# Bidirectional gated DeltaNet encoder layer on eight cores: the low part of a weight tile written over its raw tile, in rings of three and five slots

## The chip, the cores and the metric

One Trainium2 chip, all 8 cores, each with its own 256 of the 2048 tokens as output. The time is device microseconds of the slowest core. The kernel before: median 1128.69 us of 3 runs (1123.98 to 1145.1). All kernels compute in float32; a product of two float32 matrices is made of three TensorE passes over high and low parts.

## The reference, cut to what matters

```
h = rmsnorm(x, norm_w)                                   # x (1, 2048, 1024)
proj = h @ w_in                                          # w_in (1024, 6176): u_p | z_p | q | k | v | z_d | logits
y_pool = pool_mixer(u_p, pool_w, pool_scale) * silu(z_p) # windows of 2, 4, 8, 16 tokens
q, k, v = split(silu(conv5(qkv)))                        # depthwise, centred, 5 taps; 8 heads of 128
# per direction and head, over chunks: gates g, beta from the logits, decay = exp(gc_i - gc_j)
lmat = strict_lower((k * beta) @ k.T * decay)
tinv = inverse(eye + lmat)                               # T: triangular substitution
u, w = tinv @ (v * beta), tinv @ (k * beta * exp(gc))
v_new = u - w @ state
o = (q * exp(gc)) @ state + (q @ k.T * decay) @ v_new
state = state * exp(g_last) + (k * exp(g_last - gc)).T @ v_new
# forward and backward directions summed, rmsnorm per head, * silu(z_d)
y = concat([y_pool, y_dn]) @ w_out
out = rmsnorm(x + y)
```

## The kernel before

Every core repeats the projection of k and v for the seven blocks of 256 tokens that are not its own, and runs the scan over them, so that no core waits for another. The work has four stages.

**Units and tiles.** The projection is cut into 160 *units*: one weight tile of 128 output columns (w_tiles, 128 x 1024 in float32, 512 KB) times one block of tokens, 24 matmuls (L248: eight slices of the contraction, three passes each). A tile serves one to four units; `plan` lists 88 tiles, numbered 0 to 87. The first stage has units 0 to 63 (tiles 0 to 23), the stage beside the scan units 64 to 135 (tiles 24 to 63), the last scan stage (stage_own) units 136 to 159 (tiles 64 to 87, one unit each). The output stage multiplies by w_out.

**A tile's way.** SyncE's queue loads the raw tile into w_raw (load_weight, L235). ScalarE (ACT) copies its high part into w_hi (split_weight_high, L221), GpSimd subtracts that from the raw tile and writes w_lo (split_weight_low, L227), and TensorE multiplies with both. There is one w_raw up to tile 26, and two, taken in turn, from tile 27 on; w_hi and w_lo are rings of two (RING_FIRST) in the first stage and of three (RING) later. A load waits until the tile that had its w_raw before has been split by GpSimd (semaphore w_lo_done). Each load signals w_in0 or w_in1, one for each w_raw; unit_ps counts the units that TensorE has ended.

**When.** In the first stage, SyncE stores each unit's finished rows of k or v (kvq_rows, L373) two units late, and where a unit is its tile's last it then issues the load of the third tile on. In the two scan stages the programs of all engines are laid out in *steps*, one for each chunk of 128 tokens of the scan (-1 to 11 beside the scan, 12 to 17 in the last scan stage), and each step has 13 *places*, 0 to 12, at which the units' matmuls are laid in by the shares

```
SHARE = (8, 5, 5, 10, 5, 8, 8, 14, 8, 8, 16, 10, 22)
```

`spread` finds from these at which place each unit ends, and hands the list to every engine's program as `ends`; each calls fill(q) at place q. Where tile t ends (its last unit), ACT's fill evacuates the unit and splits the high part of tile t+3, GpSimd's splits its low part, and SyncE's issues the load of tile t+5:

```
if LAST_UNIT[t] == u and t + RING + 2 < len(TILES):
    load_weight(sp, a, sh, t + RING + 2)
```

In the later steps the tiles end at these places (46@3 is tile 46 at place 3). Step 7: 46@3, 47@8, 48@10, 49@12. Step 8: 50@1, 51@5, 52@7, 53@10, 54@12. Step 9: 55@0, 56@7, 57@11. Step 11: 61@4, 62@10, 63@12. Step 12: 64@3, 65@7, 66@10, 67@12. Step 13: 68@0, 69@4, 70@7, 71@10, 72@12. Step 14: 73@1, 74@5, 75@8, 76@10, 77@12. Step 15: 78@3, 79@8, 80@11. Step 16: 81@2, 82@7, 83@11. Step 17: 84@0, 85@6, 86@10, 87@12.

**The scan's own chain.** Within step n the engines work for chunk n, for the inverse T of chunk n+1, and for the decay matrix of chunk n+2:

- DVE makes L (sc_lt, L1351) from TensorE's k k^T and the decay matrix sc_dmat, and packs it (sc_lt_pack, L1307).
- SyncE writes L to DRAM (l_rows, L905) and reads its 16 x 16 diagonal blocks back in another shape (sc_l_blocks, L913).
- GpSimd inverts the blocks by substitution (invert_blocks, L1405 to L1417, with L1413 and L1415 as its inner pair), ending with sc_x_blocks (t_ready). Places 4 to 7 of its fill lie inside it. Behind it GpSimd masks the next sc_dmat (L1441).
- SyncE, which waits for t_ready behind its place 9, writes the blocks (t_rows L947, x_rows L949), waits for these, and reads them back (sc_tm L954, sc_x_odd L958). Its places 10 to 12 stand behind these.
- TensorE joins the blocks to the whole T in the next step, reading sc_tm, sc_x_odd and sc_lt_pack (L1036), and ends chunk n with the scan's products (L995, L997).
- ACT makes the exponentials of sc_dmat (L1262, eight of them in two lanes of four heads) behind its place 12.

ACT also finishes each unit of k, v and q beside the scan: silu (L1587), and for k and q the square (be_sq, L1595), of which TensorE takes the sums over a head (L1656) in places 0 and 1 of the next step.

## Time and profile before

| | |
|---|---|
| median of 3 runs | 1128.69 us (1123.98 to 1145.1) |
| profiled execution | 1124.73 us |
| its span, slowest core (5) | 1122.9 us; the cores 1101.7 to 1122.9 |
| granted TensorE clock of the cores | 0.941 to 0.951 |
| TensorE matmul | 971.3 us busy, 86% |
| VectorE (DVE) | 755.5 us, 67% |
| ScalarE (ACT) | 639.4 us, 57% |
| GpSimd (POOL) | 502.7 us, 45% |
| HBM read and written | 115.23 and 36.99 MB, 136 GB/s |

The profile is that of core 5, which ended last. A busy share is an average over four stages: an engine may be the bound in one place at 50% and be waited for by nobody in another at 90%. SP stands for SyncE, whose queue issues most DMAs in its program's order; SPq in a row is an instruction of that queue.

### The profile page before, as it was taken

Reading aid. Unit: us, or ns where it says so; the run is one execution under the profiler, and the core shown is the slowest. Engines: PE = TensorE matmul, PEld = TensorE weight load, DVE = VectorE, ACT = ScalarE, POOL = GpSimd, SP = SyncE. Lnnn points to the kernel's source line nnn. Section 1 sums busy time; section 2 is a strip of 40 time slices with the busy share of each in tenths; the row PEclk is TensorE's granted clock in tenths of the full one; section 3 lists DMA queues with packets and bytes.
Section 4 is the critical chain, followed back from the end, with each engine's and each line's share of the span. In section 5 each row is a group of like instructions: output and inputs, shape, how many; then the busy total and the mean of one; then the engine's idle time right before and its main releaser. Section 6 shows DMA issues by size and latency. Waiting matters only on the chain. (4 is left out here: it accounts for less than half of the span.)

```text
span 1122.9 us, 21970 instructions; the slowest of 8 cores (1101.7 to 1122.9 us)
## 1 busy us (share of the span) xinstructions
PE 971.3 (86%) x8110; PEld 906.3 (81%) x8110; DVE 755.5 (67%) x1488; ACT 639.4 (57%) x1440; POOL 502.7 (45%) x713
## 2 busy tenths in 40 slices
PE   2799799979786998999999898988778988899887
PEld 1688688879785997988999897888778877889765
DVE  3889878789744577887777595687845453553584
ACT  4677677337454565666777576576535544434662
POOL 2344444111247543675366457445726656651010
PEclk9899989989977898999999998999979998899899
DMA  6644333222364455445653565565464465532562
GB/s 187 173 121 137 110 86 90 77 71 81 88 155 117 135 163 142 133 132 149 170 155 93 171 193 150 159 176 135 116 205 129 129 198 130 147 112 70 169 222 96
DMA packets 176138, 153.66 MB, mean 137 GB/s; under 512 B 56080, under 2 KB 143520, under 8 KB 175008
## 3 DMA queue, kind: packets, MB, share of 16 engines
q1 hardware_dynamic: 150128, 138.23, 43.3%
q10 hardware_dynamic: 25904, 14.03, 4.1%
q8 instruction: 65, 1.06, 0.4%
q14 instruction: 41, 0.34, 0.1%
HBM read 115.23 MB, written 36.99 MB: 136 GB/s over the span
## 5 line engine op out<-in xcount | busy, mean ns | idle before, releaser
L227 POOL TENSOR_TENSOR w_lo<-w_raw,w_hi 128x1024 fp32r<-128x1024 f32 x88 | 214.5, 2440 | 345.1 <-ACT w_hi L221 343.5
L268 DVE SCALAR_TENSOR_TENSOR be_acc<-own_raw,vecs_sb,be_acc 128x256 f32<-128x256 f32 x288 | 214.9, 750 | 31.4 <-ACT be_acc L256 23.6
L268 DVE SCALAR_TENSOR_TENSOR fi_acc<-fi_row,vecs_sb,fi_acc 128x256 f32<-128x256 f32 x256 | 177.8, 705 | 35.5 <-ACT fi_acc L256 28.4
L248 PE MATMUL bank<-fi_x_hi,w_hi 128*128 128x260 f32 x512 | 153.1, 299 | 3.7 <-POOL fi_x_lo L540 3.4
L248 PE MATMUL bank<-fi_x_hi,w_lo 128*128 128x260 f32 x512 | 148.7, 290 | 0.0
L248 PE MATMUL bank<-fi_x_lo,w_hi 128*128 128x260 f32 x512 | 148.6, 290 | 0.0
L248 PE MATMUL bank<-x_late_hi,w_hi 128*128 128x260 f32 x384 | 116.6, 304 | 18.9 <-POOL w_lo L227 10.5
L221 ACT ACTIVATE w_hi<-w_raw 128x1024 fp32r<-128x1024 f32 x88 | 93.7, 1064 | 53.2 <-DMA w_raw<-in_w_tiles 53.2
L248 PE MATMUL bank<-x_own_hi,w_hi 128*128 128x272 f32 (+1 forms) x384 | 115.8, 302 | 7.8 <-POOL w_lo L227 7.8
L248 PE MATMUL bank<-x_own_lo,w_hi 128*128 128x272 f32 (+1 forms) x384 | 115.6, 301 | 0.0
L248 PE MATMUL bank<-x_late_lo,w_hi 128*128 128x260 f32 x384 | 114.9, 299 | 0.0
L248 PE MATMUL bank<-x_late_hi,w_lo 128*128 128x260 f32 x384 | 114.9, 299 | 0.0
L248 PE MATMUL bank<-x_own_hi,w_lo 128*128 128x272 f32 (+1 forms) x384 | 114.7, 299 | 0.0
L248 PEld LDWEIGHTS bank<-fi_x_hi,w_hi 128*128 128x128 f32 x512 | 101.2, 198 | 4.9 <-issue 4.2
L248 PEld LDWEIGHTS bank<-fi_x_lo,w_hi 128*128 128x128 f32 x512 | 101.1, 197 | 0.2
L248 PEld LDWEIGHTS bank<-fi_x_hi,w_lo 128*128 128x128 f32 x512 | 100.7, 197 | 0.0
L248 PEld LDWEIGHTS bank<-x_late_hi,w_hi 128*128 128x128 f32 x384 | 76.6, 199 | 20.8 <-POOL w_lo L227 11.0
L1415 POOL TENSOR_TENSOR sc_t_blocks<-sc_t_blocks,sc_product 64x14 f32<-64x14 f32 (+6 forms) x252 | 77.6, 308 | 19.7
L1413 POOL TENSOR_TENSOR sc_product<-sc_l_blocks,sc_t_blocks 64x14 f32<-64x14 f32 (+6 forms) x252 | 74.2, 294 | 18.7
L248 PEld LDWEIGHTS bank<-x_own_hi,w_hi 128*128 128x128 f32 x384 | 73.9, 192 | 10.0 <-POOL w_lo L227 8.7
L1405 POOL TENSOR_SCALAR sc_t_blocks<-sc_l_blocks 64x256 f32<-64x256 f32 x18 | 20.2, 1122 | 128.5 <-DMA sc_l_blocks<-l_rows 128.5
L248 PEld LDWEIGHTS bank<-x_late_lo,w_hi 128*128 128x128 f32 x384 | 76.3, 199 | 1.1
(236 smaller groups left out, 2287.5 us busy)
## 6 DMA issues: line engine op xcount, KB each, us to landing
w_raw<-in_w_tiles SPq DMA_DIRECT2D x88, 512.0 KB, 4.3
sc_k<-kvq_rows SPq DMA_DIRECT2D x36, 256.0 KB, 4.3
sc_dmat<-gc_rows SPq DMA_DIRECT2D x36, 256.0 KB, 5.8
l_rows<-sc_lt SPq DMA_DIRECT2D x36, 256.0 KB, 5.3
sc_tm<-t_rows SPq DMA_DIRECT2D x36, 256.0 KB, 4.7
sc_v<-kvq_rows SPq DMA_DIRECT2D x36, 256.0 KB, 6.6
kvq_rows<-be_acc ACTq DMA_DIRECT2D x69, 128.0 KB, 3.4
kvq_rows<-fi_acc SPq DMA_DIRECT2D x64, 128.0 KB, 3.4
```

What stands on the lines that cost most here:

```text
L221: act.activation(sh.w_hi[weight_slot(t)][:, :, :], sh.w_raw[raw_slot(t)][:, :, :], ACT.Copy).then_inc(sh.w_hi_done, 1)
L227: pool.tensor_tensor(sh.w_lo[weight_slot(t)][:, :, :], sh.w_raw[raw_slot(t)][:, :, :], sh.w_hi[weight_slot(t)][:, :, :].bitcast(F32), ALU. ...
L248: last = pe.matmul(bank[:, 0:width], w[:, k, :], v[:, k, part], start=(m == 0), stop=(m == 3 * KT - 1))
L268: dve.scalar_tensor_tensor(acc, row[:, at + tap:at + tap + OWN], sh.conv(x.block, tap, CONV_TILE[x.kind] + x.h), acc, ALU.mult, ALU.add).t ...
L1405: chained(pool.tensor_scalar(t[:, :, :], l_turned[:, :, :].rearrange("q s c -> q c s"), -1.0, None, ALU.mult))
L1413: chained(pool.tensor_tensor(product, l_turned[:, s, s + 1:SUB].unsqueeze(2).broadcast_to(shape), t[:, s, 0:s].unsqueeze(1).broadcast_to(s ...
L1415: chained(pool.tensor_tensor(t[:, s + 1:SUB, 0:s], t[:, s + 1:SUB, 0:s], product, ALU.subtract))
```

## The change

The low part is written over the raw tile it is made from, so raw and low are one ring: three slots (LOW_FIRST) in the first stage and five (LOW) later. w_hi keeps its rings of two and three, so the tiles' memory is the same: 1 + 2 + 2 before and 2 + 3 after in the first stage, 2 + 3 + 3 before and 3 + 5 after later. A load now waits until TensorE has ended the last unit of the tile that had the slot (unit_ps), and for the load two before it (w_in of the same parity), not for GpSimd. In the first stage the load stands ahead of the store of the unit before last and still carries the third tile on. In the scan stages it stands at the same places as before, and carries tile t+4 where it carried t+5; at the start of the stage beside the scan tiles 27 and 28 are issued as before, tile 24's end carries no load, and tile 29's stands at the end of tile 25. The splits stand where they stood.

```
@@ helpers @@
-RING_FIRST, RING = 2, 3
+RING_FIRST, RING = 2, 3
+LOW_FIRST, LOW = 3, 5
...
-def raw_slot(t):
-    ahead = N_TILES_FIRST + RING_FIRST
-    return 0 if t <= ahead else (t - ahead) % 2
...
+def low_slot(t):
+    return t % LOW_FIRST if t < N_TILES_FIRST else (t - N_TILES_FIRST) % LOW
...
+def low_ring(nc, sh, scope, slots):
+    for n in slots:
+        with nc.sbuf_tensor(f"w_raw{n}", [P, KT, P], F32) as raw:
+            sh.w_raw.append(raw)
+        sh.w_lo.append(scope.enter_context(nc.sbuf_tensor(f"w_lo{n}", [P, KT, P], F32R)))
...
 def split_weight_high(act, sh, t):
-    act.wait_ge(sh.w_in[raw_slot(t)], (len(RAW_BEFORE[t]) + 1) * 16)
+    act.wait_ge(sh.w_in[t % 2], (t // 2 + 1) * 16)
...
 def split_weight_low(pool, sh, t):
     pool.wait_ge(sh.w_hi_done, t + 1)
-    pool.tensor_tensor(sh.w_lo[weight_slot(t)][:, :, :], sh.w_raw[raw_slot(t)][:, :, :], sh.w_hi[weight_slot(t)][:, :, :].bitcast(F32),
+    pool.tensor_tensor(sh.w_lo[low_slot(t)][:, :, :], raw_weight(sh, t), sh.w_hi[weight_slot(t)][:, :, :].bitcast(F32),
                        ALU.subtract).then_inc(sh.w_lo_done, 1)

 def load_weight(sp, a, sh, t):
-    if RAW_BEFORE[t]:
-        sp.wait_ge(sh.w_lo_done, RAW_BEFORE[t][-1] + 1)
-    sp.dma_start(sh.w_raw[raw_slot(t)][:, :, :], a["w_tiles"][TILES[t], :, :, :]).then_inc(sh.w_in[raw_slot(t)], 16)
+    if t >= 2:
+        sp.wait_ge(sh.w_in[t % 2], t // 2 * 16)
+    if LAST_IN_LOW[t] is not None:
+        sp.wait_ge(sh.unit_ps, LAST_UNIT[LAST_IN_LOW[t]] + 1)
+    sp.dma_start(raw_weight(sh, t), a["w_tiles"][TILES[t], :, :, :]).then_inc(sh.w_in[t % 2], 16)
@@ first stage, SyncE @@
                     for u in units:
+                        if LAST_UNIT[UNITS[u].tile] == u and u + 1 < N_FIRST:
+                            load_weight(sp, a, sh, UNITS[u].tile + LOW_FIRST)
                         if u >= 2:
                             store(u - 2)
-                        if LAST_UNIT[UNITS[u].tile] == u and u + 1 < N_FIRST:
-                            load_weight(sp, a, sh, UNITS[u].tile + RING_FIRST + 1)
@@ stage beside the scan, SyncE @@
-                for t in (N_TILES_FIRST + RING, N_TILES_FIRST + RING + 1):
+                for t in range(N_TILES_FIRST + LOW_FIRST, N_TILES_FIRST + LOW):
                     load_weight(sp, a, sh, t)
...
-                            if LAST_UNIT[t] == u and t + RING + 2 < len(TILES):
-                                load_weight(sp, a, sh, t + RING + 2)
+                            if LAST_UNIT[t] == u and t > N_TILES_FIRST and t + LOW - 1 < len(TILES):
+                                load_weight(sp, a, sh, t + LOW - 1)
@@ last scan stage, SyncE @@
-                            if t + RING + 2 < len(TILES):
-                                load_weight(sp, a, sh, t + RING + 2)
+                            if t + LOW - 1 < len(TILES):
+                                load_weight(sp, a, sh, t + LOW - 1)
```

**SyncE, places 5 to 12 of step 8.** The loads at places 5 and 7 stand ahead of t_rows, those at 10 and 12 behind sc_x_odd. Before, the four carry tiles 56, 57, 58 and 59:

```order
L930 DMA sc_dmat<-gc_rows 128x512 [waits sc_lt_done] x2
L235 DMA w_raw<-in_w_tiles 128x1024 [waits w_lo_done] x2
L947 DMA t_rows<-sc_t_blocks 32x16x16 [waits sc_tm_in_1,sc_tm_in_0,sc_t_ready]
L947 DMA t_rows<-sc_t_blocks 32x16x16
L949 DMA x_rows<-sc_x_blocks 32x16x16
L954 DMA sc_tm_0<-t_rows 128x4x128 [waits sc_turn_ps,sc_t_stored]
L958 DMA sc_x_odd<-x_rows 64x4x128 [waits sc_join_ps]
L954 DMA sc_tm_1<-t_rows 128x4x128 [waits sc_turn_ps]
L958 DMA sc_x_odd<-x_rows 64x4x128 [waits sc_join_ps]
L235 DMA w_raw<-in_w_tiles 128x1024 [waits w_lo_done] x2
L900 DMA sc_v<-kvq_rows 128x512 [waits sc_vT_ps] x2
```

After, the same four stand there and carry tiles 55, 56, 57 and 58:

```order
L945 DMA sc_dmat<-gc_rows 128x512 [waits sc_lt_done] x2
L250 DMA w_raw<-in_w_tiles 128x1024 [waits unit_ps,w_in1]
L250 DMA w_raw<-in_w_tiles 128x1024 [waits unit_ps,w_in0]
L962 DMA t_rows<-sc_t_blocks 32x16x16 [waits sc_tm_in_1,sc_tm_in_0,sc_t_ready]
L962 DMA t_rows<-sc_t_blocks 32x16x16
L964 DMA x_rows<-sc_x_blocks 32x16x16
L969 DMA sc_tm_0<-t_rows 128x4x128 [waits sc_turn_ps,sc_t_stored]
L973 DMA sc_x_odd<-x_rows 64x4x128 [waits sc_join_ps]
L969 DMA sc_tm_1<-t_rows 128x4x128 [waits sc_turn_ps]
L973 DMA sc_x_odd<-x_rows 64x4x128 [waits sc_join_ps]
L250 DMA w_raw<-in_w_tiles 128x1024 [waits unit_ps,w_in1]
L250 DMA w_raw<-in_w_tiles 128x1024 [waits unit_ps,w_in0]
```

What moved is which tile each load carries, and what it waits for.

**ACT, place 12 of step 8**, before; the order is the same after. The split of tile 57 (the w_hi row, at the end of tile 54) stands ahead of the silu and square of a finished unit and of the exponentials of sc_dmat:

```order
L1574 ACTIVATE own_raw<-bank 128x272 [waits tap,unit_ps]
L256 ACTIVATE be_acc<-bank,vecs_sb 128x256 [waits be_sq_done,be_rev_done,be_stored4]
L221 ACTIVATE w_hi<-w_raw 128x1024 [waits unit_ps,w_in1]
L1587 ACTIVATE be_acc<-be_acc 128x256 [waits tap]
L1595 ACTIVATE be_sq<-be_acc 128x256 [waits be_sums_done,be_silu_done]
L1600 ACTIVATE own_raw<-be_acc 128x256 [waits be_rev_stored1]
L1532 DMA kvq_rows<-be_acc 128x2x128 [waits be_silu_done]
L1537 DMA kvq_rows<-own_raw 128x2x128 [waits be_rev_done]
L1262 ACT_TABLE_LOAD
L1262 ACTIVATE sc_dmat<-sc_dmat,tables 128x128 [waits sc_arg_done]
```

Nothing moved here; what changes is how early the load of that tile is issued.

**SyncE, first stage, from the load of tile 5 to the one of tile 6.** Before, a load stands behind the store of the unit before last:

```order
L373 DMA kvq_rows<-fi_acc 128x2x128 [waits fi_silu_done] x2
L235 DMA w_raw<-in_w_tiles 128x1024 [waits w_lo_done]
L373 DMA kvq_rows<-fi_acc 128x2x128 [waits fi_silu_done]
L369 DMA fi_x_raw<-in_x_state 128x2080 [waits fi_logits_t_ps,fi_x_ready]
L373 DMA kvq_rows<-fi_acc 128x2x128 [waits fi_silu_done]
L235 DMA w_raw<-in_w_tiles 128x1024 [waits w_lo_done]
```

After:

```order
L388 DMA kvq_rows<-fi_acc 128x2x128 [waits fi_silu_done] x2
L250 DMA w_raw<-in_w_tiles 128x1024 [waits unit_ps,w_in1]
L388 DMA kvq_rows<-fi_acc 128x2x128 [waits fi_silu_done] x2
L384 DMA fi_x_raw<-in_x_state 128x2080 [waits fi_logits_t_ps,fi_x_ready]
L250 DMA w_raw<-in_w_tiles 128x1024 [waits unit_ps,w_in0]
```

Each load moved ahead of one store of kvq_rows, and its wait went from GpSimd to TensorE.

## Rows read from the trace of the kernel before

**Rows 1.** Waits of PE and ACT: line, waited for: us in total, times, longest us.

```profile
ACT w_hi L221 <- DMA w_raw<-in_w_tiles: 53.2, 19, 8.3
...
PE bank L1036 <- DMA sc_x_odd<-x_rows: 20.8, 8, 4.1
```

**Rows 2.** Waits of SyncE's own queue, same columns.

```profile
SPq L235 <- POOL w_lo L227: 427.7, 67, 17.0
```

**Rows 3.** The one load of w_raw issued between 684 and 686 us.

```profile
DMA to landing us min/median/max: 3.2/3.2/3.2
```

**Rows 4.** The two loads of w_raw between 655 and 656.3 us, behind sc_x_odd.

```profile
DMA to landing us min/median/max: 5.8/6.4/6.9
```

**Rows 5.** Costliest groups, GpSimd: xcount | busy us, mean ns | idle before, releaser.

```profile
L227 POOL TENSOR_TENSOR w_lo<-w_raw,w_hi 128x1024 fp32r<-128x1024 f32 x88 | 214.5, 2440 | 345.1 <-ACT w_hi L221 343.5
...
L1415 POOL TENSOR_TENSOR sc_t_blocks<-sc_t_blocks,sc_product 64x14 f32<-64x14 f32 (+6 forms) x252 | 77.6, 308 | 19.7
L1413 POOL TENSOR_TENSOR sc_product<-sc_l_blocks,sc_t_blocks 64x14 f32<-64x14 f32 (+6 forms) x252 | 74.2, 294 | 18.7
```

**Rows 6.** Timeline of GpSimd: start us, us, line, out<-in xcount.

```profile
421.20 0.61 POOL L1417 COPY sc_x_blocks<-sc_t_blocks 32x256 f32<-32x256 f32 x1
```

**Rows 7.** Timeline of SyncE's queue at seven places, same columns.

```profile
427.78 0.89 SPq L947 DMA_DIRECT2D t_rows<-sc_t_blocks  x2
...
654.62 0.67 SPq L958 DMA_DIRECT2D sc_x_odd<-x_rows  x1
...
694.97 0.58 SPq L958 DMA_DIRECT2D sc_x_odd<-x_rows  x1
...
810.71 0.58 SPq L958 DMA_DIRECT2D sc_x_odd<-x_rows  x1
...
868.00 0.98 SPq L905 DMA_DIRECT2D l_rows<-sc_lt  x2
...
898.51 0.59 SPq L958 DMA_DIRECT2D sc_x_odd<-x_rows  x1
...
1015.18 0.58 SPq L958 DMA_DIRECT2D sc_x_odd<-x_rows  x1
```

**Rows 8.** Timeline of DVE at two places.

```profile
437.69 0.49 DVE L1307 COPY sc_lt_pack<-sc_lt 128x256 f32<-128x256 f32 x2
...
659.26 2.15 DVE L1351 SCALAR_TENSOR_TENSOR sc_lt<-bank,tables,sc_dmat 128x128 f32<-128x128 f32 x8
```

**Rows 9.** Timeline of PE; in brackets the idle time before and what ended it.

```profile
350.79 1.37 PE L1656 MATMUL bank<-consts_sb,be_sq 128*128 128x1 f32 x8 [2.42 <-ACT be_sq L1595]
...
364.07 1.12 PE L1036 MATMUL bank<-sc_tm,sc_lt_pack 128*64 128x64 f32 x16 [4.13 <-DMA sc_x_odd<-x_rows]
...
441.26 1.02 PE L1036 MATMUL bank<-sc_tm,sc_lt_pack 128*64 128x64 f32 x14 [3.75 <-DMA sc_x_odd<-x_rows]
...
695.97 3.41 PE L1656 MATMUL bank<-consts_sb,be_sq 128*128 128x1 f32 x16
...
782.30 0.69 PE L1036 MATMUL bank<-sc_tm,sc_lt_pack 128*64 128x64 f32 x16 [2.32 <-DMA sc_x_odd<-x_rows]
...
905.50 0.69 PE L1036 MATMUL bank<-sc_tm,sc_lt_pack 128*64 128x64 f32 x16
...
1021.32 0.38 PE L995 MATMUL bank<-sc_state,sc_qs 128*128 128x128 f32 x2
```

**Rows 10.** Timeline of ACT, same columns.

```profile
344.61 1.06 ACT L221 ACTIVATE w_hi<-w_raw 128x1024 fp32r<-128x1024 f32 x1 [7.85 <-DMA w_raw<-in_w_tiles]
...
653.71 0.42 ACT L1595 ACTIVATE be_sq<-be_acc 128x256 f32<-128x256 f32 x1
...
702.86 1.06 ACT L221 ACTIVATE w_hi<-w_raw 128x1024 fp32r<-128x1024 f32 x1 [8.30 <-DMA w_raw<-in_w_tiles]
...
815.76 1.28 ACT L1262 ACT_TABLE_LOAD   x1
817.05 2.46 ACT L1262 ACTIVATE sc_dmat<-sc_dmat,tables 128x128 f32<-128x128 f32 x8
```

More of the change, by code:

```diff
@@ L156 @@
 RING_FIRST, RING = 2, 3
-assert N_TILES_FIRST % RING_FIRST == 0
+LOW_FIRST, LOW = 3, 5
+assert N_TILES_FIRST % RING_FIRST == 0 and N_TILES_FIRST % LOW_FIRST == 0
 def weight_slot(t):
     return t % RING_FIRST if t < N_TILES_FIRST else (t - N_TILES_FIRST) % RING
-def raw_slot(t):
-    ahead = N_TILES_FIRST + RING_FIRST
-    return 0 if t <= ahead else (t - ahead) % 2
-RAW_BEFORE = [[b for b in range(t) if raw_slot(b) == raw_slot(t)] for t in range(len(TILES))]
-LAST_IN_SLOT = {t: max([b for b in range(t) if weight_slot(b) == weight_slot(t)], default=None) for t in range(len(TILES))}
+def low_slot(t):
+    return t % LOW_FIRST if t < N_TILES_FIRST else (t - N_TILES_FIRST) % LOW
+LAST_IN_SLOT, LAST_IN_LOW = ({t: max([b for b in range(t) if slot(b) == slot(t)], default=None) for t in range(len(TILES))}
+                             for slot in (weight_slot, low_slot))
 SQUARED = [u for u in range(N_FIRST, N_BESIDE) if UNITS[u].kind in "kq"]
@@ L213, in x_parts, with raw_weight @@
         return hi[:, :, at:at + BW], lo[:, :, at:at + BW]
+def low_ring(nc, sh, scope, slots):
[3 more added lines that the diff above has]
+        sh.w_lo.append(scope.enter_context(nc.sbuf_tensor(f"w_lo{n}", [P, KT, P], F32R)))
+def raw_weight(sh, t):
+    return sh.w_raw[low_slot(t)][:, :, :]
 def split_weight_high(act, sh, t):
-    act.wait_ge(sh.w_in[raw_slot(t)], (len(RAW_BEFORE[t]) + 1) * 16)
+    act.wait_ge(sh.w_in[t % 2], (t // 2 + 1) * 16)
     if LAST_IN_SLOT[t] is not None:
         act.wait_ge(sh.unit_ps, LAST_UNIT[LAST_IN_SLOT[t]] + 1)
-    act.activation(sh.w_hi[weight_slot(t)][:, :, :], sh.w_raw[raw_slot(t)][:, :, :], ACT.Copy).then_inc(sh.w_hi_done, 1)
+    act.activation(sh.w_hi[weight_slot(t)][:, :, :], raw_weight(sh, t), ACT.Copy).then_inc(sh.w_hi_done, 1)
 def split_weight_low(pool, sh, t):
     pool.wait_ge(sh.w_hi_done, t + 1)
-    pool.tensor_tensor(sh.w_lo[weight_slot(t)][:, :, :], sh.w_raw[raw_slot(t)][:, :, :], sh.w_hi[weight_slot(t)][:, :, :].bitcast(F32),
+    pool.tensor_tensor(sh.w_lo[low_slot(t)][:, :, :], raw_weight(sh, t), sh.w_hi[weight_slot(t)][:, :, :].bitcast(F32),
                        ALU.subtract).then_inc(sh.w_lo_done, 1)
 def load_weight(sp, a, sh, t):
-    if RAW_BEFORE[t]:
-        sp.wait_ge(sh.w_lo_done, RAW_BEFORE[t][-1] + 1)
-    sp.dma_start(sh.w_raw[raw_slot(t)][:, :, :], a["w_tiles"][TILES[t], :, :, :]).then_inc(sh.w_in[raw_slot(t)], 16)
+    if t >= 2:
[3 more added lines that the diff above has]
+    sp.dma_start(raw_weight(sh, t), a["w_tiles"][TILES[t], :, :, :]).then_inc(sh.w_in[t % 2], 16)
 def multiply_unit(pe, sh, u, bank, m0, m1):
@@ L243, in multiply_unit @@
     width = part.stop - part.start
-    w_hi, w_lo = sh.w_hi[weight_slot(x.tile)], sh.w_lo[weight_slot(x.tile)]
+    w_hi, w_lo = sh.w_hi[weight_slot(x.tile)], sh.w_lo[low_slot(x.tile)]
     for m in range(m0, m1):
@@ L411, in _ @@
                 store(N_FIRST - 1)
-                load_weight(sp, a, sh, N_TILES_FIRST + RING_FIRST)
+                load_weight(sp, a, sh, N_TILES_FIRST + LOW_FIRST - 1)
                 for n in range(NACC):
@@ L2176, in build @@
             sh.w_in = [sem(f"w_in{n}") for n in range(2)]
-            sh.w_raw = [wb("w_raw0", [P, KT, P])]
-            sh.w_hi = [wb(f"w_hi{n}", [P, KT, P], F32R) for n in range(2)]
-            sh.w_lo = [wb(f"w_lo{n}", [P, KT, P], F32R) for n in range(2)]
+            sh.w_hi = [wb(f"w_hi{n}", [P, KT, P], F32R) for n in range(RING_FIRST)]
+            sh.w_raw, sh.w_lo = [], []
+            low_ring(nc, sh, weights, range(LOW_FIRST))
             stage_first(nc, a, sh)
             with ExitStack() as scope:
-                for parts, name in ((sh.w_hi, "hi"), (sh.w_lo, "lo")):
-                    parts.append(scope.enter_context(nc.sbuf_tensor(f"w_{name}{RING - 1}", [P, KT, P], F32R)))
-                sh.w_raw.append(scope.enter_context(nc.sbuf_tensor("w_raw1", [P, KT, P], F32)))
+                sh.w_hi.append(scope.enter_context(nc.sbuf_tensor(f"w_hi{RING - 1}", [P, KT, P], F32R)))
+                low_ring(nc, sh, scope, range(LOW_FIRST, LOW))
                 sc = Scan(nc, sh, scope)
```

## The prediction, made before the changed kernel was run

> **What bounds the kernel now.** I read the waits first. TensorE has no large single releaser: eight waits for sc_x_odd make 20.8 us, and ACT sits 53.2 us before w_hi until a raw tile lands [rows 1]. SP's own queue is where the change bites: 67 waits, 427.7 us, for a low part before it may load the next raw tile [rows 2]. SP is in order, so whatever stands behind such a load is held too. One case: GpSimd finishes the blocks of T at 421.81 [rows 6], but SP issues t_rows at 427.78 [rows 7], 6.0 us later, because a load in front of it waits for a low part that GpSimd computes behind those very blocks. TensorE then waits 3.75 us for sc_x_odd, until 441.26 [rows 9]. So the kernel is a loop per scan step: L on DVE, l_rows and back by DMA, GpSimd's substitution, t_rows and x_odd by DMA, TensorE; the weight tiles are threaded through the same three in-order queues.
>
> **The change, part by part.**
>
> *SP is freed.* Its wait becomes one on a unit that TensorE ended a tile ago, always met sooner than a low part of a later tile. Three TensorE waits for x_odd (4.13, 3.75, 2.32 us, 10.2 together) follow steps in which SP stood behind a low part [rows 9]. What is late next is sc_lt_pack, ready at 438.2 [rows 8] against 441.26, so the middle one gives 2.7 and not 3.75. The sum lies between 0 and 10.2; I take 7, by that row.
>
> *Tile 29's load* no longer waits for GpSimd. ACT waited 7.85 us for it [rows 10], and 2.42 us of TensorE's wait for be_sq followed [rows 9]. Between 0 and 2.4; I take 2.4. Gains: 9.4 us.
>
> *One tile less of lead.* This is what the diff does not advertise. The load at the end of tile t now carries t+4 instead of t+5; ACT wants it at the end of t+1. Where tile t ends in places 10 to 12 of a step, the load stands behind t_rows, x_rows, tm and x_odd, which wait for GpSimd. Before, that slot held a tile wanted two tile ends on; now one wanted at the next end, which in steps 7, 8, 11, 12, 13 and 14 lies in the same step (tiles 52, 57, 66, 70, 75, 80). So these loads do not wait for TensorE alone: they wait for GpSimd's T.
>
> How long such a load takes: one alone landed in 3.2 us [rows 3]; the pair right behind x_odd took 5.8 and 6.9, 6.4 in the middle [rows 4]. I take 6.4 and keep both ends. The Trainium skill bears on this (DMA: Bandwidth & Descriptors, "Queues, rings and completion order"): on each DMA engine the descriptors of one issuer are consumed in ring order. By this the bytes of tm and x_odd stand in front of the tile, and the two rows agree. The same page fits a fixed part plus bytes over bandwidth in "Anatomy of one DMA"; by that every load would take the time of the lone one, which is the second rival.
>
> Queued behind w_hi on ACT are the silu and be_sq of a unit (0.42 us for be_sq, and for the silu of the same shape as much), a copy, a table load (1.28), and the eight exponentials of dmat (2.46, so 1.23 for the first lane), which DVE needs for L [rows 10]. TensorE waits for be_sq, DVE for the exponentials, SP for L.
>
> Tile 52: x_odd is issued by 655.29 [rows 7], less the low part that held it, 2.4 [rows 5], makes 652.9; plus 6.4 and the split's 1.06 is 660.4. be_sq starts at 660.8 against 653.71 [rows 10]. The first exponentials end 3.3 us later, 664.1, and L starts there instead of at 659.26 [rows 8]: the scan is 4.9 us later.
>
> Tile 57, next step: x_odd is out at 695.55 [rows 7]; 6.4 + 1.06 + 0.84 gives be_sq at 703.9. TensorE started the sums at 695.97, since tile 57 had been split well before, and ACT's long wait of 8.30 us was for tile 58, behind be_sq [rows 9, 10]. That is 7.9 us on top of 4.9: **12.8 us** at this point, with tile 52's own stall of TensorE inside it.
>
> Tile 66, the last split before the stage ends: 811.29 + 6.4 + 1.06 = 818.8; behind it 2.1 us of silu and copies, table 1.28, exponentials 2.46, so ACT ends at 824.6 instead of 819.51 [rows 7, 10]. The barrier waits for it: **5.1 us**.
>
> Last scan stage: l_rows at 868.00 came right behind a held load, so it gains one low part, 2.4 [rows 5, 7]. The next x_odd is out at 899.1 - 2.4 = 896.7; + 6.4 + 1.06 (tile 75) + 1.23 + 2.15 (L) + 0.5 (pack) = 908.0, where TensorE used lt_pack at 905.50 [rows 8, 9]: 2.5 us. Tiles 70 and 80 repeat the sum with about nothing to add. Tile 87 stands behind x_odd (out at 1015.8) and in front of the scan's Z on ACT: + 6.4 + 1.06 + 1.1 = 1024.3 against 1021.32 [rows 7, 9]: 3.0. Together **5.5 us**.
>
> Tiles 46, 54 and 55 come late in the middle of a step, by less than a landing; 0 to 3 us, I take 1, since ACT has pauses there.
>
> *First stage.* A load now stands in front of the store of the unit before last, and waits for the unit just ended. The store is behind it by up to one unit, and four buffers cover that. No wait of TensorE there for a low part is in the rows, so 0; -2 to +2 as bounds.
>
> *Writing over the raw tile.* Same instruction, same size. In place L1415 takes 308 ns, its partner L1413, not in place, 294 for the same shapes [rows 5]. If that held for the 2440 ns split it would be 0.1 us each, off the path except in some ten cases: 0 to 1 us. I take 0.
>
> Sum: -9.4 + 12.8 + 5.1 + 5.5 + 1 = +15.0 us. Added to the profiled execution's own 1124.73 us: 1139.7, **1140 us**. That execution is 4 us below the median of 1128.69 and 0.75 above the fastest run, so I take it as the ordinary one; against the median it is +1.0%.
>
> **The rivals.**
>
> *A. SP's freedom is all that counts* (faster). ACT is busy 57% of the time; if its later splits are absorbed by its pauses, the 9.4 us stay, and the last stage adds a few from l_rows: 1124.7 - 10 = 1114 us. For it: the 8.30 us wait for tile 58 left no TensorE gap of its size. Against it: that wait stood behind be_sq and the exponentials, tile 57's will stand before them.
>
> *B. The loads land like the lone one* (no change). At 3.2 us in place of 6.4 each of the five splits that carry the sum is 3.2 earlier; 15.0 - 5 x 3.2 = -1: 1124 us, up to 1128 where a few don't count. Against it: rows 4.
>
> *C. The loop closes* (slower). A late split delays L, so T, so the x_odd transfers, so the next split. In steps 11 to 14 and at tile 87 nothing then recovers between them, as I let it in the last stage. Its price is one full lateness (5 us, as for tile 52) for each of tiles 70, 75, 80 instead of my 2.5 in all, and no gain at x_odd: 1139.7 + 12.5 + 7 = 1159 us. It decides from the point where GpSimd, not TensorE, sets the step: T ready later than TensorE's place 10.
>
> *D. The change doesn't do what it says*: SP stays bound by its waits for T and L, the loads come when they came. That is B's time, and counted there.
>
> **How the numbers follow.** Forecast 0.50 (1132 to 1150), A 0.15 (1106 to 1120), B 0.15 (1121 to 1130), C 0.20 (1150 to 1168). The range leaves out A's lower half and C's upper half: 1114 to 1159. A measurement of this kernel can tell 2% from no change, 22 us: 1106 and 1151. Slower by over 2%: C and a little of the forecast, 0.25. Faster: A's edge, 0.04. Same: 0.71. All my ends come from core 5; the others have it in common that these tiles are the late ones.
>
> **What would show it.** SP's 427.7 us of waits for POOL go, and its waits for T (L947) and L grow. ACT's wait for w_raw grows from 53 to 80 us or more, with single waits of 8 to 15 before tiles 52, 57, 66, 75 and 80. TensorE has a new gap before the sums (L1656) near 655 and 700, and the stage gap at 807 grows by about 5. x_odd's 20.8 us shrink to some 12. I am wrong if ACT's wait grows and TensorE's gaps do not (A), or if loads behind x_odd land in under 4 us (B).

## The result, and the profile after

The changed kernel takes 1126.39 us (median of 20 runs) against 1121.07 us for the kernel before in the same runs: 1.0045 of it, 95% interval 1.0026 to 1.0064. That is 5 us slower, where 15 us were forecast (1140 us, in a range from 1132 to 1150). The direction came out right by luck: the freed SyncE and the lost tile of lead cancel (e2 below has both and is level with the kernel before), and what makes the kernel slower is a loss in the first stage that the sum had at 0. The ratios here and below leave out executions in which the cores of one die took longer at a lower granted clock, and compare each kernel with the one before on the same chip.

Waits of the changed kernel on core 5, the core of [rows 1] (line, waited for: us in total, times, longest us), and SyncE's own, with the row of its wait for T before:

```profile
ACT w_hi L234 <- DMA w_raw<-in_w_tiles: 45.4, 13, 7.0
...
PE bank L1051 <- DVE sc_lt_pack L1322: 12.8, 9, 4.3
...
PE bank L1671 <- ACT be_sq L1610: 9.7, 3, 5.3
...
PE bank L1051 <- DMA sc_x_odd<-x_rows: 7.4, 2, 6.0
```

```profile
SPq L962 <- POOL sc_x_blocks L1432: 261.8, 18, 19.6
SPq L388 <- ACT fi_acc L485: 136.7, 50, 9.5
SPq L920 <- DVE sc_lt L1366: 116.2, 34, 12.3
SPq L249 <- PE bank L263: 81.6, 21, 8.9
```

```profile
SPq L947 <- POOL sc_x_blocks L1417: 58.0, 11, 8.7
```

SyncE's 427.7 us behind GpSimd's low parts [rows 2] are gone; it waits for T (L962), for L (L920) and for TensorE (L249) instead. Of the 81.6 us for TensorE 76.9 lie in the first stage and 4.7, two waits, beside and in the last scan stage, so that SyncE is in the main bound by T there. TensorE's wait for sc_x_odd fell from 20.8 us [rows 1] to 7.4, and its waits for be_sq and for the packed L grew: in the mean over the cores from 2.6 to 12.0 us and from 6.5 to 12.0. ACT's wait for raw tiles, which the prediction had at 80 us or more with single waits of 8 to 15, is 45.4 us with 7.0 as the longest on this core, and hardly moved in the mean over the cores (49.6 before, 51.7 after). The kernel before also had a wait that the rows ahead of the prediction leave out:

```profile
PE bank L248 <- POOL w_lo L227: 18.7, 7, 5.5
```

After, TensorE's waits for w_lo from unit 63 on are 3.5 us in the mean over the cores, where they were 16.8. The first of the two predicted stalls, tile 52, and the second, tile 57 (timelines of ACT, of TensorE, and of SyncE for the second):

```profile
643.31 1.06 ACT L234 ACTIVATE w_hi<-w_raw 128x1024 fp32r<-128x1024 f32 x1 [4.33 <-DMA w_raw<-in_w_tiles]
...
644.71 0.42 ACT L1610 ACTIVATE be_sq<-be_acc 128x256 f32<-128x256 f32 x1
...
688.50 1.06 ACT L234 ACTIVATE w_hi<-w_raw 128x1024 fp32r<-128x1024 f32 x1 [6.72 <-DMA w_raw<-in_w_tiles]
...
689.90 0.42 ACT L1610 ACTIVATE be_sq<-be_acc 128x256 f32<-128x256 f32 x1
```

```profile
645.17 3.57 PE L1671 MATMUL bank<-consts_sb,be_sq 128*128 128x1 f32 x16 [2.96 <-ACT be_sq L1610]
...
690.37 3.57 PE L1671 MATMUL bank<-consts_sb,be_sq 128*128 128x1 f32 x16 [5.35 <-ACT be_sq L1610]
```

```profile
682.82 0.59 SPq L973 DMA_DIRECT2D sc_x_odd<-x_rows  x1
683.50 1.00 SPq L250 DMA_DIRECT2D w_raw<-in_w_tiles  x2
```

The load of tile 57 stands right behind sc_x_odd, lands 5.0 us later, and the split, be_sq and TensorE follow in a chain: 5.35 us of TensorE idle where [rows 9] had a sum at 695.97 without a wait.

One core is a poor gauge here: core 5 of the kernel before was 8.5 us slower than the next. So the table takes, for each run's profile, the time at which ACT takes a unit out of PSUM, less the same in the kernel before, in the mean over eight cores (us; for e7 over cores 4 to 7 in both). Each line is one execution; the first two are the same kernel taken twice, and differ by up to 1.8 us. Unit 44 lies late in the first stage, 68 at the start of the stage beside the scan, 112 ahead of tile 52's stall and 120 behind tile 57's, 135 ends that stage, 159 ends the last scan stage.

| run | unit 44 | 68 | 100 | 112 | 120 | 135 | 148 | 159 |
|---|---|---|---|---|---|---|---|---|
| changed | 5.4 | 5.6 | -3.6 | -0.7 | 6.7 | 3.3 | 10.6 | 5.2 |
| e1, the changed kernel again | 5.2 | 4.6 | -3.7 | -1.4 | 5.4 | 2.2 | 9.2 | 3.4 |
| e2, first stage old | 0.7 | -0.3 | -9.7 | -7.7 | -1.9 | -5.4 | 1.2 | -4.6 |
| e4, e2 with five tiles of lead | 1.5 | 1.4 | -7.3 | -7.9 | -13.8 | -15.6 | -21.6 | -31.1 |
| e5, five tiles, SyncE bound | 0.4 | 2.1 | 2.2 | 1.4 | 1.1 | 1.1 | 0.4 | 0.3 |
| e6, four tiles, SyncE bound | -0.1 | -0.4 | 3.8 | 9.4 | 20.5 | 18.3 | 40.4 | 43.6 |
| e7, four tiles, ahead of T | 1.3 | 0.8 | -10.8 | -11.4 | -16.8 | -17.3 | -18.3 | -29.2 |
| e11, five tiles, last stage alone | 0.7 | 0.5 | -9.2 | -7.5 | -0.7 | -4.1 | -7.8 | -15.5 |

The first line has four moves: 5.4 us lost in the first stage, 9.2 won up to unit 100, 10.3 lost up to unit 120, and then ups and downs that end at +5.

### The profile page after: what moved, and what is told of

Its sections match the earlier page's. It is cut to its first block and busy times, and to the rows that moved or that the text cites. A ratio compares the mean times of both kernels' runs of the same rounds, so it can differ in the third digit from the quotient of the medians.

```text
span 1124.8 us, 22053 instructions; the slowest of 8 cores (1109.8 to 1124.8 us)
## 1 busy us (share of the span) xinstructions
PE 976.0 (87%) x8110; PEld 911.5 (81%) x8110; DVE 748.0 (67%) x1488; ACT 638.3 (57%) x1440; POOL 512.9 (46%) x713
## 5 line engine op out<-in xcount | busy, mean ns | idle before, releaser
L240 POOL TENSOR_TENSOR w_lo<-w_raw,w_hi 128x1024 fp32r<-128x1024 f32 x88 | 217.1, 2467 | 381.5 <-ACT w_hi L234 380.3
L283 DVE SCALAR_TENSOR_TENSOR be_acc<-own_raw,vecs_sb,be_acc 128x256 f32<-128x256 f32 x288 | 199.4, 696 | 32.5 <-ACT be_acc L271 24.8
L283 DVE SCALAR_TENSOR_TENSOR fi_acc<-fi_row,vecs_sb,fi_acc 128x256 f32<-128x256 f32 x256 | 181.5, 720 | 19.8 <-ACT fi_acc L271 12.8
L263 PE MATMUL bank<-x_late_hi,w_hi 128*128 128x260 f32 x384 | 115.0, 299 | 11.9 <-PEq L370 8.4
L1430 POOL TENSOR_TENSOR sc_t_blocks<-sc_t_blocks,sc_product 64x14 f32<-64x14 f32 (+6 forms) x252 | 81.3, 323 | 19.7
L1428 POOL TENSOR_TENSOR sc_product<-sc_l_blocks,sc_t_blocks 64x14 f32<-64x14 f32 (+6 forms) x252 | 77.7, 308 | 18.7
L263 PEld LDWEIGHTS bank<-x_late_hi,w_lo 128*128 128x128 f32 x384 | 75.4, 196 | 0.3
```

Of the source, the lines that this page charges most:

```text
L240: pool.tensor_tensor(sh.w_lo[low_slot(t)][:, :, :], raw_weight(sh, t), sh.w_hi[weight_slot(t)][:, :, :].bitcast(F32), ALU.subtract).then_i ...
L263: last = pe.matmul(bank[:, 0:width], w[:, k, :], v[:, k, part], start=(m == 0), stop=(m == 3 * KT - 1))
L283: dve.scalar_tensor_tensor(acc, row[:, at + tap:at + tap + OWN], sh.conv(x.block, tap, CONV_TILE[x.kind] + x.h), acc, ALU.mult, ALU.add).t ...
L1428: chained(pool.tensor_tensor(product, l_turned[:, s, s + 1:SUB].unsqueeze(2).broadcast_to(shape), t[:, s, 0:s].unsqueeze(1).broadcast_to(s ...
L1430: chained(pool.tensor_tensor(t[:, s + 1:SUB, 0:s], t[:, s + 1:SUB, 0:s], product, ALU.subtract))
```

## The experiments

### A square: the lead of a load, and what SyncE waits for

The changed kernel again, beside the others.

> The changed kernel itself, as the mark for the runs beside it. The 20 timed runs put it at 1.0045 of the kernel before; the same is expected here, 1.002 to 1.007. In the mean over the eight cores its first stage (to the evacuation of unit 63) should again end 5 us later than before, units 64 to 100 win about 9 us back, and units 100 to 120 lose about 10.

Measured: 1.0041 (1.0026 to 1.0057); the end of unit 63 is 5.2 us later than before, units 64 to 100 win 8.9 back, units 100 to 120 lose 9.1.

The first stage's loads as before (e2), and the scan stages with five tiles of lead (e3), and both (e4). The edits:

```
     # e2: first stage, the load behind the store, and in load_weight
+    if 1 <= t <= N_TILES_FIRST + 2:
+        sp.wait_ge(sh.w_lo_done, t)
     # e3: the two scan stages
-    load_weight(sp, a, sh, t + LOW - 1)
+    load_weight(sp, a, sh, t + LOW)
```

> The first stage's loads as before (behind the store, each also waiting for GpSimd's split of the tile ahead), the ring of three and all later stages as changed. Theory: the first stage lost 5 us because raw tiles come earlier, GpSimd's subtractions then start while DVE still convolves, and DVE's operation is held until the subtraction ends (0.48 us becomes 2.5 or 4.8); then this run regains about 5 us: 1.000 of before (0.997 to 1.002). Rival: writing over the raw tile makes the split slow, or the loss is chance of the clock; then nothing is regained, 1.0045. Second rival: the slots, not the waits, matter; also 1.0045.

> In the two scan stages the load at the end of tile t carries t+5 again; it waits for TensorE's end of tile t, whose slot it takes. Five slots allow that. First stage as changed. Theory (one tile of lead is what units 100 to 120 pay for): TensorE's 9 us of waits for be_sq near the ends of steps 8 and 9 go, 7 to 9 us less than the changed kernel: 0.997 of before (0.994 to 1.000). Rival: SyncE now waits for TensorE at each tile's end, t_rows and sc_x_odd behind it come late again, and the gain is eaten: 1.003 to 1.008.

> Both of the last two edits. If both theories hold their gains add up: 5 + 8 us under the changed kernel, 0.993 of before (0.989 to 0.996). If only the first stage's holds, 1.000; if only the lead's, 0.997.

Measured: e2 0.9996 (0.9965 to 1.0028), e3 0.9807 (0.9766 to 0.9848), e4 0.9764 (0.9741 to 0.9788). The first stage's old loads give its 5 us back, as expected. The tile of lead is worth 26 us and not 7 to 9, so both expectations that count on it missed: the waits that it takes away are more than the two be_sq ones on which they rested. That an in-order queue which now waits for TensorE at each tile's end would eat the gain is refuted. The two other corners bind SyncE to GpSimd's splits again, at the same places as before:

```
     # e5 (five tiles); e6 (four tiles) has + 4 in place of + 3, and t in place of t - 1
+    elif t > N_TILES_FIRST + 3:
+        sp.wait_ge(sh.w_lo_done, t - 1)
```

> Everything as in the kernel before but where the low part is written: first stage's loads as before, tile t+5 at the end of tile t, and each load waits for GpSimd's split as before; slots three and five. This is the corner of a square (lead of five or four tiles, loads bound to GpSimd or free) that should equal the kernel before: 1.000 (0.997 to 1.003). Rival: writing over the raw tile costs something by itself, 0.1 us for each of 88 splits or more: 1.003 to 1.008.

> First stage as before; the loads of the scan stages carry t+4 and wait for GpSimd as the same places did before. The other three corners: bound, five tiles 1.000; free, five tiles 0.976; free, four tiles 1.000. Theory that the two effects add up: the loss of a tile of lead costs 25 to 28 us here too, 1.022 to 1.026. Rival: they overlap (a queue that is held anyway loses less by a late load): 1.008 to 1.015.

Measured: e5 0.9991 (0.9951 to 1.003), e6 1.0361 (1.0307 to 1.0416). Writing over the raw tile costs nothing that can be measured (the interval leaves room for 3 us): e5's subtraction takes 2429 ns in the mean, 2440 in [rows 5]. The square, all with the first stage as before:

| | five tiles of lead | four tiles |
|---|---|---|
| SyncE bound to GpSimd's split | 0.999 | 1.036 |
| SyncE free | 0.976 | 1.000 |

Freeing SyncE is worth 2.3% with five tiles and 3.6% with four, the tile of lead 2.4% free and 3.7% bound. They do not add up, and both expectations of e6 missed, theory and rival: a late load costs more, and not less, on a bound queue. ACT's and TensorE's waits on core 5 of e6, and then the same of e4:

```profile
ACT w_hi L234 <- DMA w_raw<-in_w_tiles: 147.7, 37, 14.8
...
PE bank L1675 <- ACT be_sq L1614: 29.1, 4, 16.2
```

```profile
ACT w_hi L234 <- DMA w_raw<-in_w_tiles: 25.2, 12, 3.8
...
PE bank L265 <- POOL w_lo L240: 7.1, 4, 2.6
PE bank L1053 <- DMA sc_x_odd<-x_rows: 4.8, 2, 3.4
PE bank L1673 <- ACT be_sq L1612: 3.6, 2, 3.1
```

### Which loads pay for the lost lead

```
     # e7: a tile end in places 10 to 12; the tile before it has ended by place 9
+    if q >= 10 and placed.get(t - 1, (-1, 0)) < (i, 10):
+        at[i, 9].append(t + LOW - 1)
+    else:
+        at[place].append(t + LOW - 1)
```

> First stage as before, lead of four tiles, loads free; but the load of a tile end in places 10 to 12 is issued at place 9, ahead of SyncE's wait for GpSimd's T, wherever the tile before has ended by then. Theory (the loss of lead costs by the loads that stand behind t_rows and sc_x_odd and are wanted in the same step, and by nothing else): nearly all of the 25 to 28 us come back, 0.978 of before (0.974 to 0.984). Rival: every load is late by one tile end and all of them pay a little: a third to a half comes back, 0.986 to 0.992.

Measured, from three executions: 0.9743 (0.9686 to 0.9801). With four tiles of lead, moving these loads ahead of SyncE's wait for T gives back what the fifth tile would, within the interval. The prediction's mechanism is shown: the loads behind t_rows and sc_x_odd pay. That the rest pay nothing is not shown to better than the interval's 0.6%.

```
     # e11: last scan stage only; tile 68 at its start
+    load_weight(sp, a, sh, UNITS[N_BESIDE].tile + LOW - 1)
...
-    load_weight(sp, a, sh, t + LOW - 1)
+    load_weight(sp, a, sh, t + LOW)
```

> First stage as before; lead of four tiles beside the scan, five in the last scan stage only (tile 68 is loaded at its start). From the unit times of the runs with four and five tiles, the last stage holds 15 of the 27 us that the lost tile costs, where the prediction put 5.5; theory: this run is 15 us under the one with four tiles throughout, 0.986 of before (0.983 to 0.990). Rival: the last stage's loss is a sequel of the late tiles beside the scan and stays: 0.995 to 1.000.

Measured: 0.9888 (0.987 to 0.9905), and from unit 135 to 159 the table has -11.4 us where e2 has +0.8. So 12 us of the lost tile's cost lie in the last scan stage and are its own, not a sequel of the late tiles beside the scan.

### What the first stage lost

```
     # e9: GpSimd, first stage (e13: (u + 1) in place of u)
+    pool.wait_ge(sh.tap, u * N_TAPS)
     split_weight_low(pool, sh, UNITS[u].tile + 2)
     # e14, e15: t < N_TILES_FIRST, and multiply_unit takes w_hi for w_lo there
-    pool.tensor_tensor(sh.w_lo[low_slot(t)][:, :, :], ...
+    pool.tensor_tensor(sh.w_lo[low_slot(t)][:, 0:1, :], ...
```

The old order alone (e8) and the old wait alone (e10), one execution each:

> The changed kernel, but in the first stage the load stands behind the store again; it still waits for TensorE, not for GpSimd. Read in the profile, as the end of unit 63 in the mean over the cores: changed 5.3 us later than before, first stage all old 0.7. Theory (the freed wait brings the raw tile early, and with it the subtraction into DVE's work): the order alone changes nothing, 4.5 to 6 us. Rival: the store that stands behind the load is what costs (a buffer comes free late): 0 to 1.5 us.

> The changed kernel, in the first stage with GpSimd's wait back but the load still ahead of the store. Read as the end of unit 63 in the mean over the cores against before: the theory that the wait's time is all that counts gives 0 to 2 us; the rival that the order counts gives 4 us or more.

Measured: e8 ends unit 63 7.1 us later than before, e10 21.2 us. Of e8's 7.1 us 5.6 are there at unit 44. Between units 44 and 63 TensorE has no gap in any of these runs and takes 54.8 us in the kernel before and in the changed one, at a granted clock of 1.00; e8 takes 56.3 there at 0.96, e16 (below) 57.7 at 0.91, e13 59.1 at 0.87. So where these differ, unit 44 is the fairer mark. The order alone gives nothing back. The wait alone, with the load still ahead of the store, is far worse than either; its rival had "4 us or more", but nothing of this size. ACT's waits of this run between 50 and 190 us on core 1 have a row that the changed kernel lacks there:

```profile
ACT fi_acc L273 <- DMA kvq_rows<-fi_acc: 18.8, 7, 3.8
```

The store stands behind a load that waits for GpSimd, and ACT cannot write the next unit into fi_acc until it has left. With the old order beside it (e2) the same wait is harmless.

> The changed kernel with one wait more: in the first stage GpSimd's subtraction for a tile waits until DVE has convolved the unit before the one that ends (the very unit whose silu ACT runs next). Loads stay early and wait for TensorE alone. Theory (the first stage's 5 us come from DVE being held by GpSimd's subtraction on the way to that silu): the end of unit 63 comes 0 to 2 us later than before in the mean, in place of 5.4, and the ratio is 1.000 (0.997 to 1.003). Rival (the early transfers themselves, or the store behind the load, cost): still 5 us and 1.004, or more by the added wait.

> Free loads, five tiles of lead, and the first stage with GpSimd behind the taps. If the first stage's cost is the collision, this matches the run with the old first stage and five tiles (0.976): 0.972 to 0.980. If it is not, it matches the run with the changed first stage: 0.981 to 0.985.

Measured: e9 1.0005 (0.9982 to 1.0027), but 7.7 us later at unit 31, as the changed kernel's 8.2, and 3.3 at 63; e12 0.9843 (0.9784 to 0.9902), 7.5 and 2.9 us later at the same units. e9's ratio is in its range, but neither came true in the part on the first stage, and e12 has the value of its "if it is not". The trace says why: at the place shown below, e9's subtraction is released by ACT's high part, as in the changed kernel, and not by DVE's taps. The added wait had been met, and DVE was held for as long, only in the next unit's operations: 13 taps take 12.64 us there. So the subtraction was put behind these too (e13), and, apart from that, nearly taken away (e14, e15: in the first stage these kernels leave out the product of the low part).

> As the run with the subtraction behind the taps, but behind the taps of the unit that just ended too, so that DVE has nothing at hand while GpSimd subtracts (until ACT evacuates the next unit). The run before this one held DVE for the same 2.5 and 4.8 us, only in the next unit's taps. Theory (DVE held by GpSimd is the cost): the end of unit 63 is 0 to 2 us later than before in the mean. Rival (early tiles or the order): 3 to 6 us; and TensorE, which gets the low part later, may add to it.

> In the first stage GpSimd subtracts one of the eight slices of a tile and TensorE takes w_hi in place of w_lo in all three passes (the same matmuls); later stages and all loads as changed. This leaves out the low part's product in the first stage. DVE is then held by a weight tile's subtraction for 0.3 us and not 2.4. Read as the end of unit 63 against its partner with the old loads. Theory (holding is the cost): the two end within 1.5 us of each other, and both earlier than the kernel before.

> The same with the first stage's loads as before (behind the store, waiting for GpSimd). Partner of the run with the new loads. Rival (the time at which tiles arrive costs by itself, whatever GpSimd does): this one's first stage ends 4 to 6 us earlier than its partner's, as with the full subtraction.

Measured, e13: 0.9952 (0.9907 to 0.9997), at unit 44 2.2 us earlier than before where the changed kernel is 5.4 later. At unit 63 it is 2.2 later, with the clock named above in between; e16 and e17 below have the same first stage and are 2.4 and 2.0 us early at 44, 0.5 and 0.9 late at 63. e14 and e15, one execution each, end unit 63 17.7 and 15.9 us earlier than before. Without the subtraction the changed loads cost nothing, and are 1.8 us ahead of the old ones (up to 1.5 either way was expected). So the loss needs the subtraction, and where it falls decides.

DVE's own time says the same. DVE's operations that write an fi_ tile are those of the first stage, the same in number in these runs. They take, in the mean over the cores, 243.8 us in the kernel before and 243.7 in e2, 254.5 in the changed kernel, 254.6 in e9, 217.9 in e13, and 190.0 and 191.9 in e14 and e15. Of the 10.7 us more in the changed kernel 8.2 are in fi_ss and 3.7 in the taps. That e9 is no later than 3.3 us at unit 63 with the same sum shows that the sum is not the delay itself: it counts where ACT and TensorE wait for it.

DVE's groups between 36 and 190 us on core 1 (xcount | busy us, mean ns | idle before, releaser), of the kernel before, of the changed one, and of e13:

```profile
L268 DVE SCALAR_TENSOR_TENSOR fi_acc<-fi_row,vecs_sb,fi_acc 128x256 f32<-128x256 f32 x124 | 107.3, 876 | 13.8 <-ACT fi_acc L256 10.4
L665 DVE SCALAR_TENSOR_TENSOR fi_x_raw<-fi_x_raw,vecs_sb,fi_rstd 128x260 f32<-128x260 f32 x40 | 16.4, 482 | 0.0
...
L656 DVE TENSOR_TENSOR fi_ss<-fi_squares 128x520 f32<-128x520 f32 (+1 forms) x6 | 6.3, 1046 | 0.2
```

```profile
L283 DVE SCALAR_TENSOR_TENSOR fi_acc<-fi_row,vecs_sb,fi_acc 128x256 f32<-128x256 f32 x120 | 102.2, 864 | 3.8 <-ACT fi_acc L271 0.6
L680 DVE SCALAR_TENSOR_TENSOR fi_x_raw<-fi_x_raw,vecs_sb,fi_rstd 128x260 f32<-128x260 f32 x41 | 16.9, 484 | 10.0 <-ACT fi_rstd L453 10.0
L671 DVE TENSOR_TENSOR fi_ss<-fi_squares 128x520 f32<-128x520 f32 (+1 forms) x6 | 16.6, 2768 | 0.2
```

```profile
L283 DVE SCALAR_TENSOR_TENSOR fi_acc<-fi_row,vecs_sb,fi_acc 128x256 f32<-128x256 f32 x123 | 89.6, 735 | 35.4 <-ACT fi_acc L271 32.1
L681 DVE SCALAR_TENSOR_TENSOR fi_x_raw<-fi_x_raw,vecs_sb,fi_rstd 128x260 f32<-128x260 f32 x43 | 17.7, 484 | 1.5 <-ACT fi_rstd L453 1.5
...
L667 DVE TENSOR_TENSOR fi_squares<-fi_squares 128x1040 f32<-128x1040 f32 (+1 forms) x6 | 7.5, 1243 | 0.0
L672 DVE TENSOR_TENSOR fi_ss<-fi_squares 128x520 f32<-128x520 f32 (+1 forms) x6 | 4.2, 704 | 0.2
```

The fold of the squares, fi_ss, once per block and on the way to the root that ACT takes next, is 704 ns when GpSimd is quiet, 1046 in the mean before, and 2768 in the changed kernel: the earlier subtraction now falls on it nearly every time. A tap (fi_acc) is no longer in the mean than before, 864 ns against 876. What holding does to a run of taps, seen at one place (DVE and GpSimd before, then DVE and GpSimd after; core 1):

```profile
64.15 1.53 DVE L268 SCALAR_TENSOR_TENSOR fi_acc<-fi_row,vecs_sb,fi_acc 128x256 f32<-128x256 f32 x3
70.28 4.87 DVE L268 SCALAR_TENSOR_TENSOR fi_acc<-fi_row,vecs_sb,fi_acc 128x256 f32<-128x256 f32 x4 [4.60 <-ACT fi_acc L256]
```

```profile
66.03 2.41 POOL L227 TENSOR_TENSOR w_lo<-w_raw,w_hi 128x1024 fp32r<-128x1024 f32 x1 [5.60 <-ACT w_hi L221]
68.63 4.67 POOL L540 TENSOR_TENSOR fi_x_lo<-fi_x_raw,fi_x_hi 128x2080 fp32r<-128x2080 f32 x1 [0.19 <-ACT fi_x_hi L455]
```

```profile
64.19 10.29 DVE L283 SCALAR_TENSOR_TENSOR fi_acc<-fi_row,vecs_sb,fi_acc 128x256 f32<-128x256 f32 x8
```

```profile
64.88 2.54 POOL L240 TENSOR_TENSOR w_lo<-w_raw,w_hi 128x1024 fp32r<-128x1024 f32 x1 [5.08 <-ACT w_hi L234]
67.46 4.78 POOL L555 TENSOR_TENSOR fi_x_lo<-fi_x_raw,fi_x_hi 128x2080 fp32r<-128x2080 f32 x1
```

Before, the first subtraction falls into DVE's pause. After, eight taps take 10.29 us across the two subtractions, where three take 1.53 without. At the end of the chain TensorE waits for the squares of a unit, before and after:

```profile
80.52 0.60 PE L589 MATMUL bank<-consts_sb,fi_sq 128*128 128x1 f32 x4 [1.13 <-ACT fi_sq L475]
```

```profile
82.94 0.69 PE L604 MATMUL bank<-consts_sb,fi_sq 128*128 128x1 f32 x4 [3.08 <-ACT fi_sq L490]
```

### All undone together

e16 is e13 with e3's loads, e17 is e13 with e7's.

> Loads free, the subtraction of the first stage behind all of DVE's taps at hand, and tile t+5 loaded at the end of tile t in the scan stages. If the causes are separate: the run with old first stage and five tiles (0.976) and the 0.5% that the moved subtraction gave, 0.972 of before (0.968 to 0.977). If the moved subtraction's gain was the state of that chip: 0.976 to 0.980.

> The same first stage; lead of four tiles with the late loads at place 9, ahead of SyncE's wait for T. With the old first stage this gave 0.974: expected 0.970 (0.966 to 0.976), and within 0.3% of its neighbour with five tiles, since both put every load of a tile wanted in the same step ahead of T.

Measured: e16 0.9738 (0.9704 to 0.9773), e17, from three executions, 0.9786 (0.9738 to 0.9834). e16 is as expected and the lowest ratio of all, 2.6% under the kernel before and level with e4 and e7 within the intervals. e17 missed twice: it is outside its range, and 0.5% above e16 where 0.3% was expected, though the intervals overlap. Unit 44 comes 2.4 us early in e16 as in e13, but at the end nothing of that is left over e4.

## Why the prediction was wrong

**The freed SyncE: -9.4 predicted, -25 measured (e4 against e5, 0.9764 and 0.9991 of 1121 to 1125 us).** This is the step that failed and that decides. Up to unit 100 the size is the predicted one: -7.3 less 2.2 makes -9.5 us. What is missing comes after. The prediction counted three of the eight waits for sc_x_odd (10.2 of 20.8 us) as SyncE's doing, left out TensorE's seven waits for w_lo (18.7 us) altogether, and had no term for the clock. From unit 63 to 159, in the mean over the cores, e4 is 32.6 us shorter than the kernel before. TensorE's waits for sc_x_odd fall from 21.8 us to 7.0 while those for the packed L grow from 6.5 to 9.1, and its waits for w_lo fall from 16.8 to 6.8; all its gaps together fall by 22.9 us. The other 9.7 us are TensorE's own busy time, 644.2 before and 634.6 in e4 for the same 5934 matmuls, at a granted clock of 0.943 and 0.960. So a load that SyncE holds back for GpSimd comes late at ACT and GpSimd itself (ACT's wait for raw tiles is 53.2 us before and 25.2 in e4 on core 5), and TensorE then waits for the split.

Two smaller points of this term. The middle join could gain 3.1 us by the rows (441.26 less 438.2), and not 2.7. And tile 29, put at 2.4, gave ACT its wait back (6.0 us before, 0 after, in the mean over the cores), but of TensorE's gap of 1.8 us behind it 0.8 is left in the changed kernel, 0.3 in e2 and 1.9 in e4.

**Tiles 52 and 57: +12.8 predicted.** Right in place and about in size. The landing was 5.7 us for 52 and 5.0 for 57 with 6.4 assumed. Units 112 to 120 cost 5.8 us in e2 and win 5.9 in e4, so the lost lead is 11.7 us there. Tiles 46, 54 and 55, put at 1, cost 2.6 (units 100 to 112, e2 less e4).

**Tile 66 at the stage's end: +5.1 predicted, 1 or less measured.** Between units 120 and 136 e2 and e4 keep their distance (11.9 and 11.3 us), and TensorE's gap at the start of the last stage, 13.3 us before in the mean over the cores, is 14.0 in the changed kernel. Core 5, ACT and TensorE before, then after:

```profile
814.84 0.42 ACT L1587 ACTIVATE be_acc<-be_acc 128x256 f32<-128x256 f32 x1 [4.55 <-DVE be_acc L268]
...
819.97 3.75 PE L974 MATMUL bank<-sc_state,sc_k 128*128 128x128 f32 x16 [12.49 <-PEq L1543]
```

```profile
805.76 1.06 ACT L234 ACTIVATE w_hi<-w_raw 128x1024 fp32r<-128x1024 f32 x1 [6.32 <-DMA w_raw<-in_w_tiles]
...
809.95 2.46 ACT L1277 ACTIVATE sc_dmat<-sc_dmat,tables 128x128 f32<-128x128 f32 x8
...
812.87 3.75 PE L989 MATMUL bank<-sc_state,sc_k 128*128 128x128 f32 x16 [14.23 <-PEq L1558]
```

The late split is there (6.32 us of waiting), and TensorE starts 0.46 us behind the last exponential in both kernels, as the sum had it. What it overlooked is that ACT had already waited 4.55 us for DVE's taps at this place: the late split fills that pause, and the gap grows by 1.7 us on this core.

**The last scan stage: +5.5 predicted, 12 (e11) to 16 (e4 against e2) measured.** By units (e2 less e4) about 2.7 us come at tile 70, 5.9 at 75, 2.6 at 80 and 4.1 at 87, where the sum had 0, 2.5, 0 and 3.0. In rival C's words, a late split delays L, so T, so the next load. The first two links are in the rows. On core 5 the join that had no wait in [rows 9] has 4.34:

```profile
859.03 0.69 PE L1051 MATMUL bank<-sc_tm,sc_lt_pack 128*64 128x64 f32 x16 [2.86 <-DVE sc_lt_pack L1322]
...
898.50 1.12 PE L1051 MATMUL bank<-sc_tm,sc_lt_pack 128*64 128x64 f32 x16 [4.34 <-DVE sc_lt_pack L1322]
```

GpSimd ends T in step 14 40.0 us after the T before it on this core, where e4 takes 35.3. Whether that T makes the next load later by as much was not separated, and on core 5 the join after these two waits only 0.71 us. Beside the scan C was wrong: nothing more is lost between units 120 and 135.

**The first stage: 0 (-2 to +2) predicted, +5 measured.** The prediction looked at who waits for the store and the low part, and not at what else an earlier subtraction meets: DVE's fold fi_ss and taps, held until it ends (e13 to e15 and e16 above). The Trainium skill, SBUF — State Buffer, "SBUF: two separate sides", has GpSimd and DVE share a port pair as an exclusive lock held for a whole instruction, also for a DVE operation with two SBUF inputs against a GpSimd one that reads SBUF, the loser blocking. The rows agree: fi_ss takes 704 ns alone and 2768 under subtractions that take 2467 ns in the mean.

**Rival B** is refuted by the landings: 5.0, 5.3, 6.0, 6.1 and 6.2 us for tiles 57, 70, 75, 80 and 87 on core 5. These agree with the ring order of the Trainium skill (DMA: Bandwidth & Descriptors, "Queues, rings and completion order"), but do not show that tm and x_odd in front are the reason. On the same core the middle of all 88 loads is 6.0 us, and of the loads beside the scan and after it that do not stand right behind sc_x_odd 6.8, where such loads took 3.9 before. The fit that the prediction names beside B (same page, "Anatomy of one DMA") is stated for DMAs that GpSimd issues, and these loads are SyncE's.

**Rival A** is what e4 and e7 show without the lost lead, and larger than it was priced. The terms as measured, the first two to some 5 us each by their intervals: -25 for the freed SyncE, +26 for the lost lead (e2 against e4, 0.9996 and 0.9764), +5 for the first stage; predicted were -9.4, +24.4 and 0. The lost lead came out right only in its sum, 4 too much at the stage's end against 7 to 10 too little in the last stage. The freed SyncE was off by 16 us: with it at -25 and the rest as it stood the forecast would have been 1124 us and no change, and with the first stage 1129. Its base, the profiled 1124.73 us, was itself 3.7 us above the median of the 20 runs.

What stays open: the 9.7 us of busy time go with a higher granted clock, but no run moves the clock by itself, so which of the gaps that are gone gave it back was not separated. The measured terms come from one order of the edits, and the square shows that they do not add up in every order.

## What to carry to other kernels

Count what freeing a queue is worth by every wait that ends in something the queue brings, also where another engine works on it first (here GpSimd's low part), and not by the one transfer next to it. When a ring's waits move from a late event to an early one, ask first whether the lead can stay: here slots free at the end of tile t allow the load of t+5 at that same place, and the change gave a tile of lead away for nothing (e4 and e16 are 2.4 to 2.6% faster than the kernel before, the change as it stands 0.45% slower). A load that cannot have more lead goes ahead of a wait that has nothing to do with it (e7). A late operation costs only what the pause behind it does not take up (tile 66). And an operation that starts earlier on GpSimd may start on top of one of DVE's.
